# Transposing the first tiles of three passes by DMA instead of on TensorE in an eight-core decoder trunk

## The edit

`by_dma` now also holds for the first tile of the F passes that follow an A pass and for the first tile of the second A pass (12 chunks in all). In the last tile of an A pass whose next tile goes by DMA, the two first pieces of `last_sides` come ahead of the first projection and the other two ahead of the second, where before one came ahead of each of the four; SyncE asks for their transposes in the same order, between its loads and stores. For such a first tile SyncE waits until the last tile's matmuls have read `H`.

```diff
     def by_dma(t, k):
-        return t.prev is not None and (t.pidx > 0 or t.prev.i >= 1)
+        if t.kind == "B" or (t.prev is None and (t.pidx == 0 or PASSES[t.pidx - 1][0] == "B")):
+            return False
+        return t.pidx > 0 or t.i >= 2
...
+    def last_sides(t, ci):
+        if by_dma(t.next, 0):
+            return between(ci, t.nch - 2, t.next.nch) if ci < t.nch - 2 else []
+        return between(ci, t.nch, t.next.nch)
+
     def early(t):
-        return t.prev is not None and by_dma(t.next, 0)
+        return t.prev is not None and not t.last and by_dma(t.next, 0)
...
@@ tile_a of TensorE, ScalarE and VectorE, `if t.last:`
-                    for k in between(ci, t.nch, nn):
+                    for k in last_sides(t, ci):
                         transposes(t.next.q0 + k)      # side(t, k) on ScalarE and VectorE
                     out_a(t, ci)                       # square_m / post
...
@@ SyncE, transposes(q)
-            if t.kind == "A":
+            if t.kind == "A" and t.prev is None:
+                e.wait_ge(p_up, sum(s.kind == "F" and s.pidx < t.pidx for s in tiles) * NJ)
+            elif t.kind == "A":
                 e.wait_ge(p_u, (t.k - 1) * 16)
+            elif t.prev is None:
+                e.wait_ge(p_u, sum(s.kind == "A" and s.pidx < t.pidx for s in tiles) * 16)
             else:
                 e.wait_ge(p_up, t.k * NJ)
@@ SyncE, tile_a(t)
             for k in range(2):
                 pre(t.next.q0 + k)
-                transposes(t.next.q0 + k)
+                if not t.last:
+                    transposes(t.next.q0 + k)
...
             if t.last:
                 for ci in range(t.nch):
-                    for k in between(ci, t.nch, nn):
+                    for k in last_sides(t, ci):
+                        transposes(t.next.q0 + k)
                         if k + 2 < nn:
                             pre(t.next.q0 + k + 2)
                     post(t.q0 + ci)
```

## The program it belongs to

```python
def mixer_a(h, ...):                      # chunked causal gMLP, layers 0 and 2
    u, v = jnp.split(gelu(h @ w_in), 2, axis=-1)
    v = layernorm(v, ln_g, ln_b)
    sv = einsum('gts,bnsgd->bntgd', tril(w_s), v) + b_s
    return (u * sv) @ w_out

def mixer_b(h, ...):                      # layers 1 and 3
    p = h @ w_in                          # trailing means over 2, 4, 8, 16 positions, minus self
    ...
    return (mixed * scale) @ w_out

def swiglu(h, w_gate, w_up, w_down):
    return (silu(h @ w_gate) * (h @ w_up)) @ w_down

for i in range(4):
    h = rmsnorm(x, mix_pre_g[i])
    m = mixer_a(h, ...) if i % 2 == 0 else mixer_b(h, ...)
    x = x + rmsnorm(m, mix_post_g[i])
    h = rmsnorm(x, ffn_pre_g[i])
    x = x + rmsnorm(swiglu(h, ...), ffn_post_g[i])
```

## Where the time went without the edit

| | before |
|---|---|
| median of 3 runs | 5797.1 us |
| profiled execution, its own time | 5795.8 us |
| its span (slowest core) | 5794.3 us |
| spans of the eight cores | 5776.4 to 5794.3 us |
| granted TensorE clock, mean of a core | 0.993 to 0.995 |
| PE busy | 5669.1 us, 98% |
| DVE busy | 2483.3 us, 43% |
| ACT busy | 1695.3 us, 29% |
| PE's share of the chain that ended last | 94% |
| DMA, mean | 93 GB/s |

### Its profile

The page is one execution under the profiler, slowest core; times in us unless marked ns, Lnnn a source line. Parts: engine busy times, 40 slices in busy tenths (PEclk is TensorE's granted clock), DMA queues, the critical chain, the costliest instruction groups (busy, mean ns, idle before and its releaser), DMA issues.

```text
span 5794.3 us, 87682 instructions; the slowest of 8 cores (5776.4 to 5794.3 us)
## 1 busy us (share of the span) xinstructions
PE 5669.1 (98%) x30030; PEld 2789.9 (48%) x30030; DVE 2483.3 (43%) x5531; ACT 1695.3 (29%) x3032; POOL 76.2 (1%) x107
## 2 busy tenths in 40 slices
PE   7999999999999999999999999999999999999998
PEld 3445544445545544445544455444455455444454
DVE  4656543333336533333355665433333455333333
ACT  4344421111226421111244344211121363111121
POOL 0000000000000000000000000000000000000000
PEclk9999999999999999999999999999999999999999
DMA  8333483122146633112652224812222467211221
GB/s 155 88 87 85 101 152 86 55 59 78 45 108 178 167 79 88 54 56 77 124 115 81 86 84 103 169 57 59 66 66 78 117 178 156 83 55 55 70 63 44
DMA packets 335344, 536.71 MB, mean 93 GB/s; under 512 B 190608, under 2 KB 191376, under 8 KB 334400
## 3 DMA queue, kind: packets, MB, share of 16 engines
q1 hardware_dynamic: 282704, 427.71, 25.0%
q0 software_dynamic: 52208, 103.39, 11.5%
HBM read 455.72 MB, written 134.74 MB: 102 GB/s over the span
## 4 chain that ended last, share of the span: by engine, by line
PE 94%; DVE 3%; issue 1%; DMA 1%; ACT 0%; DVEq 0%; another core or an unknown queue 0%; ACTq 0%; SPq 0%; POOL 0%; POOLq 0%
PE ps L538 42%; PE ps L441 32%; PE ps L467 8%; PE ps L500 7%; PE ps L584 4%; PE ps L508 1%; PE ps L600 1%; PE ps L418 1%; DVE TMP L869 0%; DVE TMP L865 0%; DVE MSA L963 0%; ACT JUNK L669 0%; DMA WV<-w_av 0%; DMA BIASE<-a_b_sE 0%; DMA XR<-x_in 0%
## 5 line engine op out<-in xcount | busy, mean ns | idle before, releaser
L538 PE MATMUL ps<-H,GU 128*128 128x512 bf16 (+2 forms) x12672 | 2459.1, 357 | 29.1 <-DVE G L1014 15.1
L538 PEld LDWEIGHTS ps<-H,GU 128*128 128x128 bf16 x12672 | 1241.2, 98 | 1243.6 <-issue 43.9
L441 PE MATMUL ps<-DN,G 128*128 128x512 bf16 x5632 | 1226.9, 380 | 13.0 <-DMA DN<-w_dn 7.3
L1014 DVE TENSOR_TENSOR G<-ps,SG 128x512 bf16<-128x512 f32 (+2 forms) x792 | 499.7, 633 | 1557.4 <-PE ps L538 1556.2
L742 ACT ACTIVATE SG<-ps 128x512 f32<-128x512 f32 (+2 forms) x792 | 436.2, 551 | 1852.4 <-PE ps L538 1809.5
L441 PEld LDWEIGHTS ps<-DN,G 128*128 128x128 bf16 x5632 | 551.4, 98 | 679.0 <-issue 21.0
L669 ACT ACTIVATE JUNK<-ps 128x1024 bf16<-128x1024 f32 x256 | 262.2, 1024 | 1469.8 <-PE ps L441 1469.7
L869 DVE TENSOR_TENSOR TMP<-ps,GPOST 128x1024 f32<-128x1024 f32 x256 | 313.1, 1223 | 744.5 <-ACT JUNK L669 744.4
L500 PE MATMUL ps<-H,WU 128*128 128x512 bf16 (+2 forms) x2304 | 485.8, 358 | 12.6 <-DVE BIASE L943 8.5
L467 PE MATMUL ps<-WV,H 128*128 128x512 bf16 (+1 forms) x2112 | 466.3, 383 | 15.0 <-DMA WV<-w_av 7.7
L441 PE MATMUL ps<-WO,U 128*128 128x512 bf16 x2048 | 445.6, 379 | 0.0
(11 more groups left out here) (102 smaller groups left out, 2433.5 us busy)
## 6 DMA issues: line engine op xcount, KB each, us to landing
XP<-xs SPq DMA_DIRECT2D x169, 512.0 KB, 3.7
xs<-XR SPq DMA_DIRECT2D x160, 512.0 KB, 3.1
XR<-xs SPq DMA_DIRECT2D x160, 512.0 KB, 4.4
GU<-w_gu POOLq DMA_DIRECT2D x44, 1024.0 KB, 25.3
XB<-xs SPq DMA_DIRECT2D x55, 512.0 KB, 5.2
xs<-XB SPq DMA_DIRECT2D x49, 512.0 KB, 3.0
DN<-w_dn POOLq DMA_DIRECT2D x20, 1024.0 KB, 57.3
XR<-x_in SPq DMA_DIRECT2D x32, 512.0 KB, 5.1
```

The costliest lines, as they stand in the source:

```text
L441: i = e.matmul(bank(b + hf)[0:n], lhsT=lhs(k), rhs=rhs(k, hf), start=k == 0, stop=k == nk - 1)
L538: i = e.matmul(bank(b + hf, n), lhsT=GU[jp][:, c0:c0 + 128], rhs=h[:, k * T:k * T + n], start=k == 0, stop=k == KC - 1)
L1014: e.tensor_tensor(out=G[:, j * T:j * T + n], in0=bank(place["gu", g] + 1, n), in1=SG[g % 2][:, 0:n], op=ALU.mult).then_inc(d_g, 1)
```

## Measured

The kernel now needs 2.1% more time.

The kernel became slower. The ratio of its runs to those of the kernel before is 1.021, with a 95% interval of 1.016 to 1.027; the fastest run of each is 5891.4 and 5794.3 us, 97.1 us apart.

What follows compares the result with a forecast made beforehand. TensorE was taken to bound the kernel; 0 at the first A-to-F boundary, 3 to 4 us lost at the second and 1 to 2 us gained at F-to-A gave about +2 us, 5799 us, range 5789 to 5811 us.

Steps and rivals of the forecast that it cites:

- What bounds, and what is taken away: Whole kernel: TensorE bounds, busy 98% of the span; 12 chunks of transposes at 0.46 us leave it, 5.5 us in all.
- The path: First A-to-F boundary: fourth norm awaits second transfer; first post 4 to 8 us later, last two transfers asked for behind it.
- The duration of a transfer under the loads: At the first A-to-F boundary: a transfer lands in perhaps 10 us as weight loads begin, against a 4.8 us median.
- the estimated 5 us: At the first A-to-F boundary: F's fourth pair of matmuls starts some 5 us later than before.
- The absorption: Down-weight waits hide the delay: 5.3 us at first A-to-F boundary, 0 booked; 1.6 us at second, 3 to 4 us lost.
- The F-to-A boundary: Pieces spread over three projections, v matmuls taking chunk by chunk: 1 to 2 us gained.

## Looking back

### Why the prediction was wrong

The forecast was 5799 us, nearly no change; the kernel became 1.021 times slower, its fastest run 5891.4 us. The main cause, shown: at the boundaries between passes the weights of the next pass keep the DMA engines fully busy, and beside them a transposing transfer lands after 20 to 33 us instead of the 3 to 6 it takes without them. With the weight loads held back until the transfers had landed, nothing else changed, they landed in 3.1 to 5.9 us and TensorE's wait for `H`, the transposed input of the next tile, 80 us in the changed kernel, was gone; that kernel took 1.0076 times as long as the one before, as it waits for the late weights instead (17.0 and 15.0 us) and loses at the third boundary as the changed one does.

**What bounds, and what is taken away: right.** TensorE is the bottleneck and 12 chunks at 0.46 us, 5.5 us, leave it. This is real and small beside the rest.

**The path: right but for its end.** The forecast said that the first post would wait for the second transfer and that the last two transfers would be asked for behind that post. The trace shows this chain link by link. But it let only the fourth pair of feed-forward matmuls start late. In fact the very first ones waited, for the last transfer into `H`, 40.7 and 39.3 us; the forecast had no term for that wait. This counts even without the error in the next step: with plain copies in place of the transposing transfers, which took 12.2 us in the median, near the forecast's 10, the first matmuls still waited 18 us a boundary.

**The duration of a transfer under the loads: this step failed, and it weighs most.** The forecast put "perhaps 10 us" in, doubled from the median of 4.8 us. That median comes from 172 transfers of tiles that are not the first of a pass; none took over 8.1 us. Measured were 23.2 and 21.7 us for the second transfer of the two A-to-F boundaries, and 33.5 and 32.6 us for the fourth, asked for while the third was under way. It entered the chain twice, and the slip went from the estimated 5 us to about 44 us at the second boundary and some 39 at the first. The row that could have warned was in the old trace: residual loads of 512 KB, 4.4 us in the median, took 13.5 us at this boundary. That is a factor of three for a load in rows of 4 KB, 128 of them; the forecast applied two to a transfer with eight times the packets.

**The absorption: right in kind, too small to matter.** The 5.3 and 1.6 us in which TensorE used to wait for the down weights can hide 5 us, not 44.

**The F-to-A boundary: wrong sign.** A gain of 1 to 2 us was booked because the pieces are spread and the v matmuls go chunk by chunk. It lost 12.5 us: the first transfer took 19.6 us under the loads of the gMLP weights, and the first post stood behind it. With this tile alone on the DMA and the other two back on TensorE the cores at full clock were 11 us slower than before.

**The placing** was not what made the transfers late: with one piece ahead of each projection, as before the change, the kernel took 5918 to 5951 us, worse than 5891.

**Why it is so slow.** A transposing transfer shows as 1056 packets under 512 bytes, 66 for each of the 16 DMA engines; beside it the queue of the weight loads shows 0.21 us a packet (5401 packets, 71.1% of 16 engines over 100 us) and the hardware queue 0.06 us (5163 packets, 19.3%). If an engine takes one of each in turn, that is an estimated 66 x 0.27 = 18 us for one transfer and 36 for two in flight; measured were 20 to 23 and 33. The Trainium skill's page "DMA: Bandwidth & Descriptors", section "Queues, rings and completion order", says that each DMA engine goes round its queues and changes only between packets. No run here shows the order in which an engine serves its queues, nor that what the profile counts as a packet is the unit in which it changes, so the turn-taking is argued and not shown. What is shown is that the number of packets matters: the same bytes copied plainly in 2 KB pieces (144 packets) landed after 12.2 us in the median, and in 256-byte pieces (1040 packets) after 22.3 to 36.0 us where the loads ran. That the 2 KB copy still takes 12 us, where the turn-taking estimate gives some 2, shows that this estimate isn't the whole of it; what sets that floor was not tried. It is about what the stores and loads of x took there (9 to 12 us). The Trainium skill's page "Advanced Engine Details and Errata", section "X-Bar Transpose (TRN2)", says that transposing transfers are as fast as regular ones. At a nearly equal number of packets these runs agree; against a regular copy in 2 KB pieces the transposing one took twice as long beside the loads.

### What to carry to other kernels

Take the latency of a transfer from the stretch in which it will run, with what else is loading there, and not from the median over the kernel; ask how many packets it is, since beside bulk loads the same 256 KB took 12 us in 2 KB pieces and 22 to 36 in pieces of 256 bytes. Where a transfer sits in a chain that also holds back other engines' work (here a norm, a post and then the next request), its latency counts once per link. Book the wait for the data itself as well as the waits for buffers. Before moving 5 us of work off the bottleneck to a DMA at a pass boundary, read the DMA share of that boundary: where it was 1.0 here, each of the three moves lost more than it saved.

### What the hardware showed that was not expected

- SyncE's request for a transposing transfer, 1.3 us in the median, took 14.3 and 15.5 us when another was in flight under full DMA load, so the stores and loads behind it in program order were asked for late too: at the second boundary the next store, at 4191.56, stood behind it. It is not bound to the transposing kind: behind plain copies in 256-byte pieces, of which one request took 6.0 us, the request of an ordinary store took 14.5 us instead of 0.3.
- TensorE's granted clock was 0.91 on average in the 10 us in which it stopped (it stopped at 4155.3), 0.50 (1.2 GHz) from 4160 to 4210, in which it ran only one edge projection of 3.6 us, 0.86 on average in the first 10 us of work and 1.00 (2.4 GHz) after. Beside the waits this cost little: the first F tile took 115.5 us (4210.07 to 4325.55), the next 114.0 (4325.55 to 4439.51).
- The total of bytes does not tell how late a transfer lands: 539.84 MB were moved in an execution with the weight loads held back and without, and the transposing transfers took 3.1 to 5.9 us in the one and 20 to 33 in the other.
